# A second raw weight buffer for units 0 and 2 in the groups of a hybrid SSD, conformer and PEER block

### Which function is being tuned?

```python
def mixer(u, w_in, ..., w_o):
    proj = u @ w_in                      # 272 positions, D = 2048, f32
    z, xbc, dt_raw, cf_in, gate_raw = jnp.split(proj, [OFF_Z, OFF_XBC, OFF_DT, OFF_CF], axis=-1)
    xbc = jax.nn.silu(causal_dwconv(xbc, ssd_conv_w, ssd_conv_b))
    xs, bm, cm = jnp.split(xbc, ...)
    ...
    y = ssd_chunked(xs, dt, a, bm, cm) + D * xs          # 8 groups of 4 heads
    y_ssd = gated_rmsnorm(y, z, ssd_norm_w) @ ssd_out
    c_val, c_gate = jnp.split(cf_in, 2, axis=-1)
    c = causal_dwconv(c_val * jax.nn.sigmoid(c_gate), cf_dw_w, cf_dw_b)      # 31 taps
    y_cf = jax.nn.silu(layer_norm(c, ...)) @ cf_out
    g_ssd, g_cf = jnp.split(jax.nn.sigmoid(gate_raw), 2, axis=-1)
    return (g_ssd * y_ssd + g_cf * y_cf) @ w_o

def reference(x, meta, ...):
    h = layer_norm(concatenate([meta, x]), ...)          # 16 + 256 positions, D = 2048
    h = layer_norm(ALPHA * h + mixer(h, ...), ...)
    f = peer(h, ...)      # scores h @ peer_wq, top 16 experts of 16384 for each of 8 heads,
    ...                   # rows of peer_u and peer_v gathered by index
    return layer_norm(ALPHA * h + f, ...)[:, 16:]
```

### Which lines change?

Units 0 and 2 get a second raw buffer each, the two halves of `spare`. Slabs of odd number load into it, are rounded and negated from it and are added from it; even ones use `raw[q]`. The load of slab s then waits for the remainder of slab s-2 of the same unit, no longer for that of s-1. Each of the two buffers has a semaphore of its own (`raw_in_turn`). Since five slabs make a group, a buffer's parity changes from group to group, and the loops over groups (SyncE, ScalarE) run over two groups at a time and that over slabs (GpSimd) over two slabs. Units 1 and 3, all `whi` and `wlo` buffers, TensorE's and VectorE's programs, and all slabs from `S_ADD` on stay as they were.

```diff
--- before.py
+++ after.py
@@ -93,6 +93,7 @@
         raw = [raw_all[:, i, :, :] for i in range(UNITS)]
         gain2 = raw_all[:, :, :, :].rearrange("p q k n -> p (q k n)").rearrange("p (a b) -> p a b", a=2)
         spare = sb("spare", [P, D])
+        second_raw = [spare[:, i * KU * SW:(i + 1) * KU * SW].rearrange("p (k n) -> p k n", k=KU) for i in range(2)]
         whi = [sb(f"whi{i}", [P, KU, SW], F32R) for i in range(UNITS)]
         wlo = [sb(f"wlo{i}", [P, KU, SW], F32R) for i in range(UNITS)]
         v = sb("v", [P, 2, SEQ])
@@ -190,6 +191,7 @@
         meta_loaded, gain_loaded, param_loaded, keys_loaded = (sem(n) for n in (
             "meta_loaded", "gain_loaded", "param_loaded", "keys_loaded"))
         raw_loaded = [sem(f"raw_loaded{i}") for i in range(UNITS)]
+        raw_in_turn = {q: [sem(f"raw_in_turn{q}_{par}") for par in range(2)] for q in BY_DMA}
         c_cols_loaded = [sem(f"c_cols_loaded{i}") for i in range(UNITS)]
         hi_ready, neg_ready, unit_done = sem("hi_ready"), sem("neg_ready"), sem("unit_done")
         lo_ready = [sem(f"lo_ready{i}") for i in range(UNITS)]
@@ -282,6 +284,23 @@
             _, landed, before = LAST_V[k % NF]
             eng.wait_ge(landed, before + 16 * (k // NF + 1))
 
+        def turn_of(s, turn):
+            return (s % 2, s // 2 + 1) if turn is None and isinstance(s, int) and s < S_ADD else turn
+
+        def group_turn(h, r, j):
+            o = 5 * r + S_GROUP + j
+            return o % 2, h * 5 + (o // 2 + 1)
+
+        def raw_buffer(q, turn):
+            if q in BY_DMA and turn and turn[0]:
+                return second_raw[BY_DMA.index(q)]
+            return raw[q]
+
+        def raw_landed(s, q, turn):
+            if q in BY_DMA and turn:
+                return raw_in_turn[q][turn[0]], turn[1] * 16
+            return raw_loaded[q], (s + 1 - (S_ADD if q in BY_DMA else 0)) * 16
+
         def low_done(eng, s, q, stage):
             if stage == "first" or q in BY_DMA and stage == "group":
                 eng.wait_ge(lo_landed[q], s * 16 + 16)
@@ -310,22 +329,31 @@
             def unit_rows(w, q, at, n):
                 return w[q * KU * P:(q + 1) * KU * P, ds(at, n)].rearrange("(k p) n -> p k n", p=P)
 
-            def load(s, w, at, before="late"):
-
+            def raw_free(s, q, before, turn):
+                if q in BY_DMA and turn:
+                    if not (isinstance(s, int) and s < 2):
+                        low_done(sp, s - 2, q, "group")
+                elif not (isinstance(s, int) and s == 0):
+                    low_done(sp, s - 1, q, before)
+                settle(sp)
+
+            def load(s, w, at, before="late", turn=None):
+
+                turn = turn_of(s, turn)
                 for q in range(UNITS):
-                    if not (isinstance(s, int) and s == 0):
-                        low_done(sp, s - 1, q, before)
-                        settle(sp)
-                    sp.dma_start(raw[q][:, :, :], unit_rows(w, q, at, SW)).then_inc(raw_loaded[q], 16)
-
-            def load_bc(s, g):
-
+                    raw_free(s, q, before, turn)
+                    sp.dma_start(raw_buffer(q, turn)[:, :, :], unit_rows(w, q, at, SW)).then_inc(
+                        raw_landed(s, q, turn)[0], 16)
+
+            def load_bc(s, g, turn=None):
+
+                turn = turn_of(s, turn)
                 for q in range(UNITS):
-                    low_done(sp, s - 1, q, "group")
-                    settle(sp)
-                    sp.dma_start(raw[q][:, :, 0:P], unit_rows(w_in, q, g * P + OFF_XBC + D, P)).then_inc(
-                        raw_loaded[q], 16)
-                    sp.dma_start(raw[q][:, :, P:SW], unit_rows(w_in, q, g * P + OFF_XBC + D + GROUPS * P, P)).then_inc(
+                    raw_free(s, q, "group", turn)
+                    dst = raw_buffer(q, turn)
+                    sp.dma_start(dst[:, :, 0:P], unit_rows(w_in, q, g * P + OFF_XBC + D, P)).then_inc(
+                        raw_landed(s, q, turn)[0], 16)
+                    sp.dma_start(dst[:, :, P:SW], unit_rows(w_in, q, g * P + OFF_XBC + D + GROUPS * P, P)).then_inc(
                         c_cols_loaded[q], 16)
 
             load(0, w_in, OFF_DT)
@@ -341,16 +369,19 @@
             sp.dma_start(head[:, 0:1], A["ssd_dt_bias"][0].rearrange("(h o) -> h o", o=1)).then_inc(param_loaded, 16)
             sp.dma_start(head[:, 1:2], A["ssd_a_log"][0].rearrange("(h o) -> h o", o=1)).then_inc(param_loaded, 16)
             sp.dma_start(dboth, A["ssd_d"][0].partition_broadcast(P)).then_inc(param_loaded, 16)
-            def load_group(g, before="group"):
-                load(g * 5 + S_GROUP, w_in, g * SW + OFF_XBC, before)
-                load_bc(g * 5 + (S_GROUP + 1), g)
-                load(g * 5 + (S_GROUP + 2), w_in, g * SW + OFF_VAL, "group")
-                load(g * 5 + (S_GROUP + 3), w_in, g * SW, "group")
-                load(g * 5 + (S_GROUP + 4), w_in, g * SW + OFF_CGATE, "group")
-
-            load_group(0, "first")
-            with sp.Fori(1, GROUPS) as g:
-                load_group(g)
+            def load_group(h, r, before="group"):
+                g = h * 2 + r
+                load(g * 5 + S_GROUP, w_in, g * SW + OFF_XBC, before, group_turn(h, r, 0))
+                load_bc(g * 5 + (S_GROUP + 1), g, group_turn(h, r, 1))
+                load(g * 5 + (S_GROUP + 2), w_in, g * SW + OFF_VAL, "group", group_turn(h, r, 2))
+                load(g * 5 + (S_GROUP + 3), w_in, g * SW, "group", group_turn(h, r, 3))
+                load(g * 5 + (S_GROUP + 4), w_in, g * SW + OFF_CGATE, "group", group_turn(h, r, 4))
+
+            load_group(0, 0, "first")
+            with sp.Fori(0, GROUPS // 2 - 1) as h:
+                load_group(h, 1)
+                load_group(h, 2)
+            load_group(GROUPS // 2 - 1, 1)
             def load_pair(i, before, between):
                 load(i * 2 + S_SSD, w_in, i * SW + OFF_GSSD, before)
                 load(i * 2 + (S_SSD + 1), ssd_out, i * SW, between)
@@ -410,22 +441,24 @@
                     pool.tensor_tensor(wlo[q][:, :, :], raw[q][:, :, :], f32(whi[q][:, :, :]), ALU.subtract).then_inc(
                         lo_ready[q], 1)
 
-            def add_raw(s, q):
+            def add_raw(s, q, par=0):
                 if isinstance(s, int) and s == 0:
                     pool.wait_ge(neg_ready, q + 1)
                 else:
                     pool.wait_ge(neg_ready, s * len(BY_DMA) + (BY_DMA.index(q) + 1 + UNITS - S_GROUP * len(BY_DMA)))
                 settle(pool)
-                pool.dma_start(f32(wlo[q][:, :, :]), raw[q][:, :, :], accum_op=ALU.add).then_inc(lo_landed[q], 16)
+                pool.dma_start(f32(wlo[q][:, :, :]), raw_buffer(q, (par,))[:, :, :], accum_op=ALU.add).then_inc(
+                    lo_landed[q], 16)
 
             for q in range(UNITS):
                 add_raw(0, q)
-            with pool.Fori(S_GROUP, S_ADD) as s:
-                for q in range(UNITS):
-                    if q in BY_DMA:
-                        add_raw(s, q)
-                    else:
-                        low_parts(s, (q,))
+            with pool.Fori(0, (S_ADD - S_GROUP) // 2) as i:
+                for o in (S_GROUP, S_GROUP + 1):
+                    for q in range(UNITS):
+                        if q in BY_DMA:
+                            add_raw(i * 2 + o, q, o % 2)
+                        else:
+                            low_parts(i * 2 + o, (q,))
             with pool.Fori(S_ADD, S_WQ + 2) as s:
                 low_parts(s)
 
@@ -761,17 +794,19 @@
             act.nop().then_inc(q_copied, 1)
             act.nop().then_inc(sc_copied, 2)
 
-            def high_parts(s, units=range(UNITS), bc=None, negated=False):
-
+            def high_parts(s, units=range(UNITS), bc=None, negated=False, turn=None):
+
+                turn = turn_of(s, turn)
                 for q in units:
-                    act.wait_ge(raw_loaded[q], s * 16 + 16)
+                    act.wait_ge(*raw_landed(s, q, turn))
                     if bc is not None:
                         act.wait_ge(c_cols_loaded[q], bc * 16 + 16)
                     if not (isinstance(s, int) and s == 0):
                         act.wait_ge(unit_done, s * UNITS + (q + 1 - UNITS))
-                    act.activation(whi[q][:, :, :], raw[q][:, :, :], ACT.Copy).then_inc(hi_ready, 1)
+                    act.activation(whi[q][:, :, :], raw_buffer(q, turn)[:, :, :], ACT.Copy).then_inc(hi_ready, 1)
                     if negated and (q in BY_DMA or isinstance(s, int) and s == 0):
-                        act.activation(wlo[q][:, :, :], raw[q][:, :, :], ACT.Copy, scale=-1.0).then_inc(neg_ready, 1)
+                        act.activation(wlo[q][:, :, :], raw_buffer(q, turn)[:, :, :], ACT.Copy, scale=-1.0).then_inc(
+                            neg_ready, 1)
 
             def sqrt_table():
 
@@ -826,9 +861,10 @@
                 act.activation(edec[:, :], T1[:, 6 * HEADS:7 * HEADS], ACT.Copy).then_inc(tabs_copied, 1)
 
 
```

(31 more changed lines are left out.)

### What does the profiler show before the change?

One profiled execution on the slowest core, in us unless ns is written; L12 is line 12 of the kernel. 1 busy time (PEld: TensorE's weight loads), 2 busy tenths in 40 slices (PEclk: granted clock), 3 DMA queues, 4 the chain that ended last, 5 costly groups with the idle time before them and its releaser, 6 DMA issues.

```text
span 2543.6 us, 32835 instructions
## 1 busy us (share of the span) xinstructions
PE 2098.7 (83%) x11162; PEld 1495.9 (59%) x11162; DVE 1368.3 (54%) x2201; ACT 792.6 (31%) x1058; POOL 1388.6 (55%) x882
## 2 busy tenths in 40 slices
PE   5989999999899999984678878876777777777776
PEld 4889989998899999984334434422233322323222
DVE  6376676666542222248856746755445444444444
ACT  4556666666356554342011011011100100001000
POOL 2445555455689888756656565644444434333432
PEclk9999999999899999997889989999999999999999
DMA  8888888888656665637999999999999999999997
GB/s 239 205 222 208 224 209 220 223 214 223 183 177 186 186 186 183 218 125 297 359 395 377 387 409 368 390 421 376 422 421 422 422 421 421 422 422 422 422 422 292
DMA packets 295308, 784.77 MB, mean 309 GB/s; under 512 B 16484, under 2 KB 215860, under 8 KB 228660
## 3 DMA queue, kind: packets, MB, share of 16 engines
q0 software_dynamic: 86976, 585.14, 61.6%
q1 hardware_dynamic: 208260, 198.72, 25.2%
HBM read 733.47 MB, written 2.10 MB: 289 GB/s over the span
## 4 chain that ended last, share of the span: by engine, by line
DMA 44%; PE 16%; issue 14%; POOL 12%; DVE 8%; ACT 5%; POOLq 0%; SPq 0%; DVEq 0%; ACTq 0%
DMA mem_b<-in_peer_v,route 20%; POOL wlo L410 10%; DMA gain<-in_peer_u,route 9%; PE ps L741 8%; DMA wlo<-raw_all 7%; DMA raw_all<-in_w_in 6%; PE ps L499 2%; PE ps L501 2%; PE ps L500 2%; ACT whi L772 1%; ACT wlo L774 1%; POOL mem_b L433 1%; DMA mem_a<-in_peer_u,route 1%; DVE gain L1560 1%; DVE mem_a L1469 1%
## 5 line engine op out<-in xcount | busy, mean ns | idle before, releaser
L741 PE MATMUL ps<-mem_b,rinv 128*128 128x512 f32 x1920 | 916.3, 624 | 330.0 <-DMA mem_b<-in_peer_v,route 241.2
L741 PEld LDWEIGHTS ps<-mem_b,rinv 128*128 128x128 f32 x1920 | 361.2, 197 | 866.8 <-issue 474.5
L410 POOL TENSOR_TENSOR wlo<-raw_all,whi 128x1024 fp32r<-128x1024 f32 x264 | 705.4, 2678 | 165.6 <-ACT whi L772 164.9
L499 PE MATMUL ps<-h_split,whi 128*128 128x272 f32 (+1 forms) x2064 | 608.6, 295 | 43.2 <-DMA wlo<-raw_all 24.3
L501 PE MATMUL ps<-h_split,wlo 128*128 128x272 f32 (+1 forms) x2064 | 593.4, 288 | 0.0
L500 PE MATMUL ps<-h_split,whi 128*128 128x272 f32 (+1 forms) x2064 | 592.3, 287 | 0.0
L433 POOL DMA_INDIRECT mem_b<-in_peer_v,route x248 | 277.5, 1119 | 499.1 <-PE ps L741 435.8
L772 ACT ACTIVATE whi<-raw_all 128x1024 fp32r<-128x1024 f32 x356 | 374.6, 1057 | 486.9 <-PE ps L501 348.7
L1560 DVE CUSTOM_DVE_ANT_0 gain<-gain,rows 128x2048 f32<-128x2048 f32 x120 | 284.7, 2373 | 272.1 <-DMA gain<-in_peer_u,route 263.8
L499 PEld LDWEIGHTS ps<-h_split,whi 128*128 128x128 f32 x2064 | 394.3, 191 | 61.9 <-issue 27.1
L500 PEld LDWEIGHTS ps<-h_split,whi 128*128 128x128 f32 x2064 | 394.0, 191 | 5.1 <-issue 4.8
(11 more groups left out here) (253 smaller groups left out, 2030.4 us busy)
## 6 DMA issues: line engine op xcount, KB each, us to landing
raw_all<-in_w_in SPq DMA_DIRECT2D x196, 512.0 KB, 4.7
wlo<-raw_all POOLq DMA_DIRECT2D x92, 512.0 KB, 5.4
raw_all<-in_w_in SPq DMA_DIRECT2D x64, 256.0 KB, 4.7
raw_all<-in_ssd_out SPq DMA_DIRECT2D x32, 512.0 KB, 3.4
raw_all<-in_cf_out SPq DMA_DIRECT2D x32, 512.0 KB, 3.4
raw_all<-in_w_o SPq DMA_DIRECT2D x32, 512.0 KB, 3.5
raw_all<-in_peer_wq SPq DMA_DIRECT2D x32, 512.0 KB, 14.9
mem_b<-in_peer_v,route POOLq DMA_INDIRECT x248, 15.2
```

The lines of the kernel that those rows point to most:

```text
L410: pool.tensor_tensor(wlo[q][:, :, :], raw[q][:, :, :], f32(whi[q][:, :, :]), ALU.subtract).then_inc(lo_ready[q], 1)
L499: pe.matmul(o, w_hi, hi, start=(k == 0), stop=False)
L741: last = pe.matmul(v_bank(tile_v, c), diag[b], vbuf[b][:, c * 512:(c + 1) * 512], start=False, stop=False, skip_group_check=True)
```

### What were the times without the change?

| | |
|---|---|
| time, median of 3 runs | 2539.28 us (2533.16 to 2542.4) |
| profiled execution: its own time, its span | 2545.54 us, 2543.6 us |
| TensorE matmul busy | 2098.7 us (83%) |
| VectorE / ScalarE / GpSimd busy | 54% / 31% / 55% |
| DMA: moved, mean rate | 784.77 MB, 309 GB/s |
| `wlo` by ScalarE and DMA | 92 accumulating DMAs of 512 KB |
| weight loads from `w_in` | 196 of 512 KB, 64 of 256 KB |

### What did the forecast say?

TensorE was taken to bound the groups more than the weight path; 11 us saved from waits for adds plus 3 us from waits for activations made 14 us, giving 2525 us, range 2508 to 2545.

### Did it help?

New time over old: 0.9972, so close to no change.

| | before | after |
|---|---|---|
| time, median of 20 runs each | 2542.39 us | 2537.06 us |
| ratio, 95% interval | | 0.9972 (0.9961 to 0.9983) |
| span of the profiled execution | 2543.6 us | 2537.6 us |

A forecast was written before the change was run, and what follows sets the result against it.

The forecast's parts named there:

- TensorE bounds the groups and loses 19 us to late adds: In the groups: TensorE 92 to 93% busy; its matmuls wait 19 us in 600 us for the DMA add finishing wlo.
- 11 of these 19 us come back: TensorE's waits for adds over all groups: the second raw buffers were to save 11 of 19 us.
- the load's ring: Units 0 and 2: add 6.89 us, load 4.85, two copies 2.0, next add 7.33; the second buffer takes add and load out.
- the issue at 1.3 us: Units 0 and 2: issuing the add, about 1.3 us of the 10.6 us from freed unit to finished add.
- the single `whi` and `wlo` would keep about 1.5 us of wait in slabs with nothing between: Freed unit to finished add takes 10.6 us, TensorE's other three units about 9.1; about 1.5 us of wait stays.
- The ring through `whi` and `wlo`: Freed unit, two copies 2.0 us, issue about 1.3, add 7.3: 10.6 us, which the second raw buffers leave in place.
- ScalarE would stop waiting for raw data: ScalarE's 85.5 us of waits for raw data in the groups should mostly vanish.
- Of the waits for its activations 3 us were to come back: TensorE's waits for two ScalarE activations over all groups: 3 of 10.5 us saved, as ScalarE comes to them earlier.
- the add could become slower beside earlier loads: Shared DMA engines: each add 0.5 us longer, 20 us more waits over 40 slabs, about 2545 us; chance of slower 0.12.
- everything behind the groups starts earlier by as much: Behind the groups: the projection pairs and the gathers start earlier by the 14 us saved.

### Why the gain was only a third of the forecast

**What set the outcome.** A group has five slabs of 256 columns, and each slab four units of weight rows. In the groups, the weights of units 0 and 2 pass two restraints in series. One is the load, which could not start before the add of the slab before had landed; the second buffer removes it. The other lies on GpSimd: in the third slab of each group the add of unit 2 is issued behind the subtraction for unit 1, and that subtraction stands still while VectorE runs a burst of 8 convolution taps on two tiles (16 instructions, 6.4 us): it took 7.7 us (median), and 2.4 us where the burst is left out. The change removes only the first restraint. TensorE's waits for adds were 16.4 us before and 15.9 us after it in groups 2 to 8: 7.7 us came back at the load's place, and 7.2 us were lost again, 5.3 of them behind that subtraction. What gain there is came from ScalarE's activations, for which TensorE waited 4.9 us less. The measured times, by what is removed (median and ratio to the kernel before, the single run without an interval):

```
                                        one raw buffer            two raw buffers
as it was                               -                         2537.06 us, 0.9972
add issued ahead of the subtraction     2546.06 us, 1.0000        2517.05 us, 0.9888
8 taps fewer, no burst on VectorE       2548.2 us,  1.0002        2517.99 us
```

Either restraint removed alone gives at most 5 us, both together 27 to 28 us. The second buffers are worth 5 us in the kernel as it stands, and 29 us (2546.06 - 2517.05) once the add no longer stands behind the subtraction. That is shown by the runs; the kernel with the other order leaves nothing out, the one with fewer taps an incomplete convolution.

The 28 us are more than the two restraints' waits in the groups. By the traces, issuing the add first gave the kernel with two buffers 15 us up to the eighth group (a matmul that comes once in each started there at 567.6 instead of 582.4 us), and 9 us more behind the groups. There TensorE's waits for subtractions, which taps hold up too, went from 7.7 to 0.4 us, and the mean granted clock from 650 to 700 us was 0.97 instead of 0.83. That the held subtraction met the taps later there is chance as far as these runs show. With fewer taps instead, the first gather came 15 us earlier than in the kernel before, and the rest of the 27 us rests on a single run. The clock also bears on the kernel with the order alone: in its traced execution, 9 us above its median, TensorE's longer waits went with a mean granted clock of 0.98 against 1.00 from 80 to 650 us. How much of the zero gain is clock and how much is waits was not measured.

**That TensorE bounds the groups and loses 19 us to late adds** in 600 us was read about rightly (15.2 us in 480 us; 16.4 us from 80 to 650 us).

**That 11 of these 19 us come back** is the step that failed. TensorE still waited 15.9 us for adds from 180 to 660 us after the change. The forecast knew two holders of an add, the load's ring and the single `whi` and `wlo`. Sorted by unit, only 8.9 us in seven groups, at unit 0 of the second slab, were the load's; they fell to 1.2 us. The other 7.5 us, at unit 2 of the third slab, were held by GpSimd's order, and grew to 12.8 us, as TensorE came there earlier and the add was issued at the end of the same burst as ever. The sign stood in the rows that the forecast quoted from the chain: between the two copies on ScalarE and the add of 7.33 us lay `POOL wlo L410` with 3.10 us and an issue of 1.59 us. The sum passed over the subtraction and priced the issue at 1.3 us; at this place, after the change, the add was issued 3.6 us behind its negated input.

**That the single `whi` and `wlo` would keep about 1.5 us of wait in slabs with nothing between** did not come true: with two raw buffers and the add issued in time, TensorE's waits for adds were 5.8 us from 80 to 650 us, in 40 slabs. The ring through `whi` and `wlo` was not the limit.

**That ScalarE would stop waiting for raw data** was right: 85.5 us to 14.4 us. Of the waits for its activations 3 us were to come back; those for the Silu fell from 8.4 to 3.5 us, which is 4.9 us. This is as large as the whole gain in the groups (from the first to the eighth, 585.5 - 78.1 = 507.4 us became 582.4 - 79.7 = 502.7), and it is the load's ring too: with the order changed but one buffer, the Silu stood behind two late loads and cost 21.3 us.

**That the add could become slower beside earlier loads** was named as the way to 2545 us. The adds did become slower, from 5.4 to 7.3 us from issue to landing (medians, 180 to 660 us). A likely reason, not isolated by a run, is that SyncE now issues its loads in pairs: one subtraction ends and frees the load of unit 1 or 3, and that of unit 2 or 0 follows 0.6 to 1.3 us later. It was not what capped the gain, for with fewer taps the third slab's add of unit 2 took even longer (8.2 us) and was not waited for. But it is a real price: with a second buffer for unit 0 alone, the adds of unit 0 went from 5.7 to 7.5 us and the kernel was 0.45% slower (1.0022 to 1.0068); for unit 2 alone there was no gain (1.0018, 0.9988 to 1.0048). How much the adds' length costs with both buffers was not measured by itself.

**That everything behind the groups starts earlier by as much** held roughly where the add was issued first with two raw buffers (the first gather 24 us earlier, the time 28 us shorter). For the change alone the two profiled executions show 3.3 us at the end of the last group and 0.4 us at the first gather: TensorE's waits for GpSimd's subtractions, nearly all behind the groups, grew from 5.0 to 7.7 us, and the mean granted clock from 540 to 660 us fell from 0.99 to 0.96. Most of the 6 us between these two executions fell into the gathers, whose program is unchanged, so these traces do not show the gain of the groups arriving at the end. One execution of each is too little to tell 5 us apart at that point; the 5.3 us rest on the 20 runs of each.

### What carries over to other kernels?

Before a wait for X is booked as gain for a faster supply of X, sort it by the instance (which slab, which unit) and follow each back to what issued it: in an in-order queue the item ahead can be the one that is late. A second buffer pays only where the load's wait for the free buffer is the last to end; where two restraints act in series, removing either gives next to nothing, and the second one brings the gain of both. Half a remedy can be worse than none: a second buffer for unit 0 alone cost 0.45%.

### What did the runs show of the hardware?

GpSimd's subtraction of two SBUF tensors (128 x 1024) took 2.4 us alone and 7.5 us when started 1.1 us into VectorE's run of 16 tap instructions of 128 x 256 with two SBUF inputs; it ended 2.2 us behind the run, as if it had begun at its end. It got no turn between instructions of 0.4 us each, and the 16 of them took 6.41 and 6.40 us in the two traces. Behind the groups another took 13.04 us, again ending 2.2 us behind its run of 38. The Trainium skill, page "SBUF — State Buffer", section "SBUF: two separate sides", says that VectorE and GpSimd share a pair of ports under an exclusive lock, held for a whole instruction, also by a VectorE operation with two SBUF inputs against a GpSimd operation that reads SBUF. The trace agrees in that the subtraction is held up, 7.5 us against 2.4 us; by these figures, a subtraction once held stayed held to the end of the run, over 14 instructions here and 28 behind the groups.

Not every subtraction that begins in a run is held. With two buffers and the add issued first, one subtraction began 0.25 us behind the first of 22 taps and was not held; there VectorE stood still, and the 22 took 10.95 us instead of the 8.79 us of the changed kernel:

```profile
621.15 2.50 POOL L441 TENSOR_TENSOR wlo<-raw_all,whi 128x1024 fp32r<-128x1024 f32 x1 [0.40 <-ACT whi L811]
620.90 10.95 DVE L1225 SCALAR_TENSOR_TENSOR gain<-mem_a,cfw,gain 128x256 f32<-128x256 f32 x22
638.04 8.79 DVE L1220 SCALAR_TENSOR_TENSOR gain<-mem_a,cfw,gain 128x256 f32<-128x256 f32 x22
```

What decides who gets the turn was not tested.

A subtraction that starts earlier into such a burst does not end earlier, so an engine's busy time can grow (63.76 to 74.93 us in 120 us) without more work.
